# Groups of two picks instead of four in the expert mixer's dots, GELU, gate products and diagonals

## The edit

A group holds two picks instead of four, so there are 384 groups of one GELU, one gate product and two diagonals instead of 192 with four diagonals. The small tiles `dots`, `gelu` and `weight` have four parts of two columns instead of two parts of four. `DOT_AHEAD`, `WEIGHT_AHEAD`, the slots and the eight diagonals stay, so the group of picks `2g` and `2g + 1` is handled at `t = 2g - 2`.

```diff
--- before.py
+++ after.py
@@ -32,7 +32,8 @@
 DEEP, SHALLOW = 7, 28
 SLOTS = 4
 COLS = 4
-GROUP = 4
+GROUP = 2
+GROUPS = 4
 DIAGS = 8
 LOW = -3.0e38
 ADA_T, IN_T, OUT_T, Q_T = 24, 7, 4, 8
@@ -311,9 +312,9 @@
 
         u_rows = sb("u_rows", [P, SLOTS, D])
         v_rows = sb("v_rows", [P, SLOTS, D])
-        dots = sb("dots", [P, 2, GROUP])
-        gelu = sb("gelu", [P, 2, GROUP])
-        weight = sb("weight", [P, 2, GROUP])
+        dots = sb("dots", [P, GROUPS, GROUP])
+        gelu = sb("gelu", [P, GROUPS, GROUP])
+        weight = sb("weight", [P, GROUPS, GROUP])
         diag = sb("diag", [P, DIAGS, P])
 
         w_landed = [sem(f"w_landed{i}") for i in range(DEEP)]
@@ -781,14 +782,14 @@
             def weigh(g):
 
                 act.wait_ge(u_free, (g + 1) * GROUP)
-                nc.scalar.activation(gelu[:, g % 2, :], dots[:, g % 2, :], ACT.Gelu).then_inc(gelu_ready, 1)
+                nc.scalar.activation(gelu[:, g % GROUPS, :], dots[:, g % GROUPS, :], ACT.Gelu).then_inc(gelu_ready, 1)
                 act.wait_ge(weight_ready, g + 1)
                 for m in range(GROUP):
                     n = g * GROUP + m
                     if n >= DIAGS:
                         act.wait_ge(v_free, n - DIAGS + 1)
                     nc.scalar.activation(diag[:, n % DIAGS, :], ident[:], ACT.Copy,
-                                         scale=weight[:, g % 2, m:m + 1]).then_inc(diag_ready, 1)
+                                         scale=weight[:, g % GROUPS, m:m + 1]).then_inc(diag_ready, 1)
 
             beside = Beside(modulation(0), modulation(1), *[mixer(s) for s in range(4)], *[late(s) for s in range(4)],
                             *[roots(s) for s in range(4)], roots_y(), second(1), second(3), norms(), sums(), results(), loads())
@@ -1071,13 +1072,13 @@
                 dve.wait_ge(u_landed[n % SLOTS], 16 * (n // SLOTS + 1))
                 V.tensor_tensor_reduce(out=u_rows[:, n % SLOTS, :], in0=u_rows[:, n % SLOTS, :], in1=h2[:, turn % NB, :], scale=1.0,
                                        scalar=0.0, op0=ALU.mult, op1=ALU.add,
-                                       accum_out=dots[:, g % 2, n % GROUP:n % GROUP + 1]).then_inc(u_free, 1)
+                                       accum_out=dots[:, g % GROUPS, n % GROUP:n % GROUP + 1]).then_inc(u_free, 1)
 
             def weigh(g):
                 b = g * GROUP // PICKS % NB
                 k = g * GROUP % PICKS
                 dve.wait_ge(gelu_ready, g + 1)
-                V.tensor_tensor(weight[:, g % 2, :], gelu[:, g % 2, :],
+                V.tensor_tensor(weight[:, g % GROUPS, :], gelu[:, g % GROUPS, :],
                                 gw[:, b].rearrange("p h k -> p (h k)")[:, k:k + GROUP], ALU.mult).then_inc(weight_ready, 1)
 
             dve.wait_ge(iota_ready, 1)
```

## The computation

```python
q = (x @ wq).reshape(T, PEER_HEADS, 2, PEER_KEY_DIM // 2)      # 384 tokens, 8 heads
s1 = jnp.einsum('thd,nd->thn', q[:, :, 0], k1).astype(jnp.float32)
s2 = jnp.einsum('thd,nd->thn', q[:, :, 1], k2).astype(jnp.float32)
v1, i1 = lax.top_k(s1, PEER_TOPK)                              # 16 of 128 keys
v2, i2 = lax.top_k(s2, PEER_TOPK)
cand_s = (v1[..., :, None] + v2[..., None, :]).reshape(T, PEER_HEADS, PEER_TOPK * PEER_TOPK)
cand_i = (i1[..., :, None] * PEER_N_KEYS + i2[..., None, :]).reshape(...)
top_s, pos = lax.top_k(cand_s, PEER_TOPK)                      # 16 picks a head, 128 a token
idx = jnp.take_along_axis(cand_i, pos, axis=-1)
g = jax.nn.softmax(top_s, axis=-1).astype(h.dtype)
...
def one_chunk(args):                                           # 128 tokens
    xc, ic, gc = args
    a = jnp.einsum('td,tkd->tk', xc, u[ic])
    return jnp.einsum('tk,tkd->td', gc * jax.nn.gelu(a, approximate=False), v[ic])
```

## Baseline

| | us |
|---|---|
| time before, median of 3 runs | 2681.5 |
| lowest and highest | 2679.1, 2687.37 |
| span of the profiled execution | 2677.2 |
| busy PE / PEld | 2167.1 (81%) / 1124.3 (42%) |
| busy DVE | 1556.7 (58%) |
| busy ACT | 668.8 (25%) |
| busy POOL | 1728.6 (65%) |
| chain that ended last | PE 33%, DMA 22%, POOL 21%, DVE 13%, issue 9%, ACT 2% |

### One profiled run, no edit

One profiled execution on the slowest core, in us unless ns is written; L12 is line 12 of the kernel. 1 busy time (PEld: TensorE's weight loads), 2 busy tenths in 40 slices (PEclk: granted clock), 3 DMA queues, 4 the chain that ended last, 5 costly groups with the idle time before them and its releaser, 6 DMA issues.

```text
span 2677.2 us, 24118 instructions
## 1 busy us (share of the span) xinstructions
PE 2167.1 (81%) x7331; PEld 1124.3 (42%) x7331; DVE 1556.7 (58%) x3943; ACT 668.8 (25%) x1667; POOL 1728.6 (65%) x1585
## 2 busy tenths in 40 slices
PE   6859999977788787787877799998877877777776
PEld 4646655633344333343432465555433433222222
DVE  0146566665657775544464656667576788554444
ACT  1223254132211121213231323532222121111111
POOL 1125666557676766786777566566667776777775
PEclk9779999989999999998999899999989999999999
DMA  9979999999999999999999799899989999999998
GB/s 315 303 236 352 385 339 320 342 327 376 346 395 393 394 390 385 372 397 348 382 383 378 295 387 388 298 331 332 345 312 360 358 369 333 366 387 408 409 408 312
DMA packets 359636, 954.02 MB, mean 356 GB/s; under 512 B 29249, under 2 KB 159573, under 8 KB 359381
## 3 DMA queue, kind: packets, MB, share of 16 engines
q0 software_dynamic: 222976, 810.02, 80.3%
q1 hardware_dynamic: 99348, 98.60, 11.1%
q10 hardware_dynamic: 37184, 43.86, 4.8%
HBM read 950.00 MB, written 2.36 MB: 356 GB/s over the span
## 4 chain that ended last, share of the span: by engine, by line
PE 33%; DMA 22%; POOL 21%; DVE 13%; issue 9%; ACT 2%; SPq 0%; DVEq 0%; ACTq 0%
PE ps L1406 17%; POOL v_rows L495 11%; POOL u_rows L488 10%; DMA v_rows<-in_peer_v_dram,idx 10%; DMA u_rows<-in_peer_u_dram,idx 10%; DVE u_rows L1072 5%; PE ps L1176 5%; PE ps L1225 3%; PE ps L1357 2%; PE ps L1220 1%; PE ps L1155 1%; DMA ring<-in_w_ada_dram 1%; DMA v_rows<-in_w_ada_dram 1%; ACT diag L790 1%; PE ps L1329 1%
## 5 line engine op out<-in xcount | busy, mean ns | idle before, releaser
L1406 PE MATMUL ps<-v_rows,diag 128*128 128x512 f32 x3072 | 1512.1, 626 | 399.7 <-DMA v_rows<-in_peer_v_dram,idx 227.9
L1072 DVE CUSTOM_DVE_ANT_0 u_rows<-u_rows,h 128x1024 f32<-128x1024 f32 x768 | 940.7, 1227 | 899.8 <-DMA u_rows<-in_peer_u_dram,idx 893.0
L495 POOL DMA_INDIRECT v_rows<-in_peer_v_dram,idx x768 | 840.4, 1094 | 483.4 <-PE ps L1406 317.8
L488 POOL DMA_INDIRECT u_rows<-in_peer_u_dram,idx x768 | 864.8, 1126 | 374.6 <-issue 227.3
L1406 PEld LDWEIGHTS ps<-v_rows,diag 128*128 128x128 f32 x3072 | 563.7, 197 | 1179.3 <-issue 918.1
L790 ACT ACTIVATE diag<-ident,weight 128x128 f32<-128x128 f32 x768 | 245.3, 390 | 516.1 <-DVE weight L1080 516.1
L784 ACT ACTIVATE gelu<-dots 128x4 f32<-128x4 f32 x192 | 39.4, 205 | 881.1 <-DVE dots L1072 878.7
L1176 PE MATMUL ps<-hT,q_tile 128*128 128x128 f32 (+1 forms) x1024 | 180.5, 330 | 0.0
L1176 PEld LDWEIGHTS ps<-hT,q_tile 128*128 128x128 f32 x1024 | 160.6, 194 | 34.9 <-issue 22.7
L1225 PE MATMUL ps<-ring,hT 128*128 128x256 f32 x416 | 96.0, 385 | 4.0 <-ACTq L590 4.0
L784 ACT ACT_TABLE_LOAD x71 | 91.1, 1283 | 31.2 <-DVE dots L1072 24.2
(11 more groups left out here) (190 smaller groups left out, 1491.9 us busy)
## 6 DMA issues: line engine op xcount, KB each, us to landing
ring<-in_w_ada_dram SPq DMA_DIRECT2D x38, 1024.0 KB, 16.5
q_tile<-in_peer_wq_dram ACTq DMA_DIRECT2D x32, 1024.0 KB, 12.6
ring<-in_w_in_dram SPq DMA_DIRECT2D x23, 1024.0 KB, 17.1
ring<-in_w_out_dram SPq DMA_DIRECT2D x15, 1024.0 KB, 14.6
u_rows<-in_peer_u_dram,idx POOLq DMA_INDIRECT x768, 6.6
v_rows<-in_peer_v_dram,idx POOLq DMA_INDIRECT x768, 6.6
u_rows<-in_w_ada_dram SPq DMA_DIRECT2D x5, 1024.0 KB, 17.6
v_rows<-in_w_ada_dram SPq DMA_DIRECT2D x5, 1024.0 KB, 12.0
```

What stands on the lines that cost most here:

```text
L488: nc.gpsimd.indirect_dma_start(u_rows[:, n % SLOTS, :], None, table_u, bass.IndirectOffsetOnAxis(idx[:, turn % NB, k:k + 1], 0)).then_inc( ...
L495: nc.gpsimd.indirect_dma_start(v_rows[:, n % SLOTS, :], None, table_v, bass.IndirectOffsetOnAxis(idx[:, turn % NB, k:k + 1], 0)).then_inc( ...
L1072: V.tensor_tensor_reduce(out=u_rows[:, n % SLOTS, :], in0=u_rows[:, n % SLOTS, :], in1=h2[:, turn % NB, :], scale=1.0, scalar=0.0, op0=ALU ...
L1406: ins_ = M.matmul(ps_y[:, half * 512:(half + 1) * 512], diag[:, n % DIAGS, :], v_rows[:, n % SLOTS, half * 512:(half + 1) * 512], start=(n ...
```

## A guess before measuring

GpSimd's queue was taken to bound the last stretch; earlier, TensorE, the gathers' landing and VectorE in turn. VectorE 4 us, ScalarE 2 to 3 and diagonal waits 8 made +15 us: 2696 us, likely 2672 to 2742.

## On the chip

New time over old: 1.0176, so slower.

| | before | groups of two |
|---|---|---|
| median, us | 2684.4 | 2732.0 |
| lowest and highest, us | 2679.1, 2688.1 | 2721.6, 2742.8 |
| ratio to before | 1 | 1.0176 (95% interval 1.0144 to 1.0207) |
| span of the profiled execution, us | 2677.2 | 2723.0 |

A forecast was written before the change was run, and what follows sets the result against it.

The forecast's parts named there:

- The argument that held: Gate products: still behind the dot four picks after a group's first; first halves no sooner, second halves two dots later.
- the last stretch, with nothing but picks: End of the kernel: GpSimd's queue sets the pace, about 2.55 us a pick; groups of two leave it alone.
- the forecast's 2.55: GpSimd's time per pick in us in the last stretch, summed as 0.99 + 0.30 + 0.94 + 0.30.
- the sum: Whole kernel: 4 us for VectorE, 2 to 3 for ScalarE, 8 for diagonal waits; together +15 us, 2696 us.
- ScalarE's other work is held at twice as many points: ScalarE's program: its work besides the groups is held up at twice as many points; no size given.
- The term for diagonal waits: TensorE's weight loads: new waits of 5% of 237 us, 12 us, less what DMA and GpSimd hide, 8 us.
- The instructions: VectorE: 192 more gate products, 30 us, 4 on the path; ScalarE: 192 more GELUs, 39 us.
- The table loads: ScalarE, between attention exponentials: 18 more GELU excursions, 36 loads of 1.28 us, 46 us of its 85 us.
- The rival outcome: ScalarE's bursts of four diagonals evened out; TensorE loses a tenth of 237 us waiting: about 2660 us; faster had chance 0.14.

## Afterwards

### Why the prediction was right in direction and three times too small

**The forecast was 15 us slower, with a range up to 2742 us and 0.56 for slower; 47 us were measured.** Ratio 1.0176, interval 1.0144 to 1.0207. The argument that held: with the same places in the programs, a pair's gate product stands behind the same dot as a set of four's did, so no pick is served sooner and every second pair is served later. That the last stretch, with nothing but picks, keeps its pace held for most picks: the v gathers start 2.56 us apart there on the median in both kernels (the four durations behind the forecast's 2.55 add up to 2.53). But ten of them were over 2.7 us apart instead of five, and picks 656 to 760 took 271.9 us instead of 267.1, some 5 of the 47 us. The cause of these is open, since a kernel of groups of four with nothing but the copy moved three picks earlier took 271.6 us there too. That the time lies within the range is owed to the range's width: the sum had neither the main cause nor the size of the second one.

**Main cause, missed: the copy of a turn's sum.** Each engine runs its program in order. At `t` = 128 of a turn ScalarE's program has first the group due there and then, at the same `t`, the copy of the finished sum, without which TensorE can't begin the next turn. In groups of four no group is due there. In groups of two the one for picks 130 and 131 is, and it waits for a gate product behind the dot of pick 134. TensorE's five stops between the turns grew from 2.8 to 3.1 us each to 7.1 to 8.5, 23.5 us in sum. With the copy alone issued one pick earlier the kernel took 2693.9 us (1.0035) instead of 2732.0: 38 us back, with stops of 2.2 us. With that wait alone added to the groups of four it took 2709.2 us (1.0082) with stops of 6.7 us: 22 us more than without, by the ratio. So the copy is between half and four fifths of the loss, by whether it is put into the old kernel or taken out of the changed one; the later diagonals, below, are enough for the rest. The gain of the first exceeds its stops (5.3 us less, five times, are 27 us), as the loss of the second does (22 for 19). Two things lie behind a long stop. GpSimd's v gathers stand still behind TensorE (391 us of waits fell to 344 with the copy moved), and so restart late: in the 14 us behind each stop the DMA engines were 38 to 61% busy in the changed kernel, 89 to 98% before. And TensorE came back from its idle time at a lower granted clock: in the same 14 us it was 0.83 and 0.87 on the mean of the five stops in two traces of the changed kernel, 0.93 before, 0.90 with the copy issued one pick earlier and 0.80 with the wait added to the groups of four. The 0.06 to 0.10 between changed and before, over five times 14 us, is 4 to 7 us of TensorE's work at full clock (an estimate from these rows). How much of the excess is either wasn't measured by itself.

**The step that failed** is "ScalarE's other work is held at twice as many points", which was named and given no price. The sum had 8 us for new diagonal waits and none for what stands behind them. The right question was which single piece of ScalarE's other work TensorE can't go on without: there are five of those, and the waits' view of the kernel before had them as five waits for `soft`, 14.3 us.

**The term for diagonal waits** was 8 us and is the second step that failed, in size. TensorE's waits for diagonals rose from 156 to 276 us and its waits for v rows fell from 228 to 111: the wait changed its name. The cost of the later diagonals alone, with nothing else of the change, was 0.8% (2694.4 us, 1.0054, against 2681.5 us, 0.9974, with the second half of each four made two picks later or not). In pairs, with the copy put right, the remainder over the fours was 0.6%. So this term should have been 16 to 21 us by these ratios. Added to the 22 us of the late copy in groups of four, it makes 38 to 43 of the 47 us; the two weren't run together in groups of four.

**The instructions** had 4 us on VectorE and, table loads included, 2 to 3 us on ScalarE. With 192 more GELUs and 192 more gate products at the old places the kernel took 2685.9 us (0.9996, 0.9976 to 1.0017): nothing that can be measured within 0.2%, about 5 us either way, so the forecast's few us can't be told from none.

**The table loads** were counted as 36 more; the trace has 33 more (151 to 184). With them and the earlier diagonals the kernel was still faster than before (2668.9 us, below). Taking 123 loads out of the groups of four, by an activation that needs no table, left 2686.3 us (1.0026), no gain, though that kernel retrieves other rows in its second layer. This is a fact of this kernel's slack. The Trainium skill (ScalarE: Activation LUTs, What ACT_TABLE_LOAD costs) puts a switch at 1283 ns for the load and 1380 ns more for a drain, 2.66 us in all; by that page 33 switches would be about 88 us of ScalarE, an estimate. The trace agrees with the load's 1283 ns and shows no drain. ScalarE of the kernel before:

```profile
1620.76 0.38 ACT L625 ACTIVATE h<-ps 128x256 f32<-128x256 f32 x1 [3.50 <-PE ps L1225]
1621.25 1.28 ACT L604 ACT_TABLE_LOAD   x1
1622.54 0.21 ACT L604 ACTIVATE gw<-gw 128x16 f32<-128x16 f32 x1
1622.78 1.28 ACT L784 ACT_TABLE_LOAD   x1
```

The load starts 0.11 us after the activation ahead of it has ended, and the next activation 0.01 us after the load; over all 151 loads of that trace the median gaps are 0.02 and 0.01 us. The measurement decides: 1.3 to 1.4 us a switch.

**Left open.** Pairs and fours without the GELU's table came out equal (both 1.0026), where lateness should have kept the pairs 0.5% behind. Those two retrieve other rows in the second layer than the real kernels, so the comparison is loose, but how the 0.6% is shared between lateness and loads in the pairs isn't settled. Lateness alone is enough for it in the fours, and undoing it in the pairs (issuing four picks ahead) brought 0.5 to 0.9% at unchanged table loads. The small gain of the copy issued one pick earlier in groups of four (0.9974) is open too; part of the 0.6% and 0.8% above rests on it.

**The rival outcome** (finer groups even out ScalarE's bursts, 2660 us) didn't come at these places. What did gain was another thing, issuing earlier: groups of two issued four picks ahead, with the copy ahead of the group in its way, took 2668.9 us (0.9946, 0.9923 to 0.9968), with TensorE's waits for diagonals at 20 us. How much of that needs the smaller group isn't shown, since groups of four weren't run further ahead.

### What to carry to other kernels

When a group of work is split in an in-order program, list what stands at the new issue points behind it, and ask for each piece whether another engine stops until it is done: five copies out of PSUM, each issued behind one more wait, cost more here than 384 new instructions. A wait's total is no price, since 120 us of new waits for one operand replaced 117 us for the other. And a smaller group was worth something only once it was also issued earlier; at the old distance half of its parts came later and none sooner.

### What the runs showed of the hardware that was not expected

A switch of ScalarE's table costs 1.28 us and no drain beside it, as shown above. A longer stop of TensorE was followed by a lower granted clock: over the 14 us behind a stop, 0.78 to 0.89 for the ten stops of 7.1 to 8.5 us in two traces of the changed kernel, 0.88 to 1.00 for the five of 2.8 to 3.1 us before (0.78 for one of 2.8 us in groups of two at the old places), and 1.00 for all five of 1.1 us. So a stop can cost more than its length; what of the clock's fall is owed to the stop alone no run separates. A pure reordering without any effect on the stops (the copy issued one pick earlier in the groups of four) gave 0.9974 (0.9955 to 0.9994), with no cause found. Differences of a quarter of a per cent shouldn't be read here as an effect of the mechanism that an edit was meant to change.
